# Moving weight splits, a low part, row normalisations and the last block's rows to other places in the engines' order of a transformer layer

## What was changed

It moves work in seven places. (1) Of the constants only the identity is loaded ahead of the input tiles; the first weight slice comes in four column quarters, one after every two tiles, and its first pass runs in two halves of 256 tokens. (2) In the gate passes the last chunk of the next slice is split after the probabilities' evacuation. (3) The gate-up matrix is loaded and split before the low-rank projection. (4) finish_a runs at most once after a branch product. (5) Three of the next per-layer slice's low chunks come ahead of the wait for the last product. (6) The last block's down projection uses banks 0 and 1, its rows are evacuated to y_last with an index tile of their own, and the block before is evacuated ahead of the last two weight chunks. (7) The banks of the final sums are rotated by one pair.

```diff
-        FIN_AFTER = {0: (0,), 1: (1,), 2: (2,), 4: (3,), 5: (4,), 7: (5, 6), 9: (7,)}
+        FIN_AFTER = {0: 0, 1: 1, 3: 2, 4: 3, 5: 4, 6: 5, 7: 6, 8: 7}
...
+        y_last = zn[0]
...
+        wq_ld = (ln_ld, l2_ld, z_ld, w_loaded)
...
+        def pair(t):
+            return 2 * ((t + 1) % HELD)
...
-            sp.dma_start(cst[:, :], a["cst"]).then_inc(cst_ld, 16)
+            sp.dma_start(ident, a["cst"][:, K_ID:K_ID + P]).then_inc(cst_ld, 16)
             for t in range(NT):
                 sp.dma_start(x_nat[t], tile(x, t)).then_inc(x_ld[t], 16)
-                if t == 1:
-                    sp.dma_start(raw[:, 0, 0:KC // 2, :], w_first[:, 0:KC // 2, :]).then_inc(ln_ld, 16)
-                if t == NT // 2 - 1:
-                    sp.dma_start(raw[:, 0, KC // 2:KC, :], w_first[:, KC // 2:KC, :]).then_inc(w_loaded, 16)
+                if t % 2:
+                    c = slice(t // 2 * P, (t // 2 + 1) * P)
+                    sp.dma_start(raw[:, 0, :, c], w_first[:, :, c]).then_inc(wq_ld[t // 2], 16)
+            sp.dma_start(cst[:, P:K_ALL], a["cst"][:, P:K_ALL]).then_inc(c_ld, 16)
...
-            load_slice(S_LR, cols(w_in, C_LR, P), P)
-            load_slice(S_GQ, cols(w_in, C_GQ))
-            load_slice(S_R, cols(w_in, C_R))
             sp.wait_ge(gu_one, 1)
             for r in (R_H, R_L, R_W, R_U):
                 sp.dma_start(gup[r:r + RANK, :], a["gla_gate_up"][0]).then_inc(gu_ld, 16)
...
+            load_slice(S_LR, cols(w_in, C_LR, P), P)
+            load_slice(S_GQ, cols(w_in, C_GQ))
+            load_slice(S_R, cols(w_in, C_R))
...
-            def scatter(b, k):
-                pool.wait_ge(y_st, b * 16 + 16)
-                pool.sem_inc(t_pool, 1)
-                pool.tensor_copy(idy, slots[:, bass.ds(b, 1), 1]).then_inc(idx_ok, 1)
+            def scatter(b, k, rows=y_s, at=idy):
+                if rows is y_s:
+                    pool.wait_ge(y_st, b * 16 + 16)
+                    pool.sem_inc(t_pool, 1)
+                pool.tensor_copy(at, slots[:, bass.ds(b, 1), 1]).then_inc(idx_ok, 1)
...
-                scatter(pool.snap(n_blocks + (k - 3)), n_blocks * 2 + (k - 3))
+                to = {} if k < 2 else {"rows": y_last, "at": idx}
+                scatter(pool.snap(n_blocks + (k - 3)), n_blocks * 2 + (k - 3), **to)
...
-            slice_halves(S_SQ, B_SQ, whole=(4 + NT, TL_X), after=later_x)
+            def first_pass():
+                pe.wait_ge(w_lo, 1)
+                pe.wait_ge(pj_free[0], B_SQ + 1)
+                for g in range(2):
+                    pe.wait_ge(tp_lo, 4 + 4 * (g + 1))
+                    n = slice(g * SL // 2, (g + 1) * SL // 2)
+                    for k in range(KC):
+                        for x, y in THREE:
+                            ins = pe.matmul(bank(0)[:, n], wgts[x][:, k, 0:P], acts[y][:, k, n],
+                                            start=k == 0 and (x, y) == (0, 0), stop=k == KC - 1 and x == 1)
+                ins.then_inc(pj_done[0], 1)
+            first_pass()
...
-            def down_proj(b, at=KC, midway=None):
+            def down_proj(b, at=KC, midway=None, out=5):
...
-                pe.wait_ge(y_ev, b * 2 + 2)
-                pe.sem_inc(t_pe, 1)
+                if out == 5:
+                    pe.wait_ge(y_ev, b * 2 + 2)
+                    pe.sem_inc(t_pe, 1)
...
-            down_proj(last_b, at=0)
+            down_proj(last_b, at=0, out=0)
             for t in range(HELD):
-                if t == 2:
-                    pe.wait_ge(y_ev, last_b * 2 + 4)
+                if t in (1, HELD - 1):
+                    pe.wait_ge(y_ev, last_b * 2 + (2 if t == 1 else 4))
...
-                            split(i + (S_GATE + 1), n + B_GATE)
+                            split(i + (S_GATE + 1), n + B_GATE, chunks=range(WC - 1))
...
                         func(pT_s[:, h * SL:(h + 1) * SL], bank(2 + h)).then_inc(pt_ev, 1)
+                    if j == 3:
+                        split(i + (S_GATE + 1), n + B_GATE, chunks=range(WC - 1, WC))
...
+            act.wait_ge(gu_ld, 96)
+            func(gup_op, gup.rearrange("p (k n) -> p k n", k=FC)).then_inc(gu_one, 1)
             evac_lr(0)
             split(S_GQ, B_LR)
...
-            act.wait_ge(gu_ld, 96)
-            func(gup_op, gup.rearrange("p (k n) -> p k n", k=FC)).then_inc(gu_one, 1)
...
-                    split_expert(2, b, d_h, ring_down, y_done, True, range(1, WC))
+                    split_expert(2, b, d_h, ring_down, y_done, True, range(1, 2))
                     y_out(b - 1)
+                    split_expert(2, b, d_h, ring_down, y_done, True, range(2, WC))
...
-            y_out(last_b)
+            y_out(last_b, y_last, 0)
...
-                        low(i + (S_GATE + 1))
+                        low(i + (S_GATE + 1), chunks=range(WC - 1))
...
                     dve.tensor_copy(oT_s[:, :, (j % 2) * CHUNK:(j % 2 + 1) * CHUNK], heads_of(bank(6), CHUNK)
                                   ).then_inc(ot_ev, 1)
+                    if j == 3:
+                        low(i + (S_GATE + 1), chunks=range(WC - 1, WC))
...
+            dve.wait_ge(gu_one, 2)
+            dve.tensor_tensor(gup_op[R_U:R_ALL], gup[R_U:R_ALL, :].rearrange("p (k n) -> p k n", k=FC),
+                              f(gup_op[R_U:R_ALL]), ALU.subtract).then_inc(gu_one, 1)
             lr_low(0)
             low(S_GQ)
...
+                    if (i, t) == (0, NT - 1):
+                        low(S_PG + 1, chunks=range(WC - 1))
...
                     if i == 0 and t == NT - 1:
-                        low(S_PG + 1)
+                        low(S_PG + 1, chunks=range(WC - 1, WC))
```

More of the change, by code:

```diff
@@ L63 @@
 ARENA = 24900
-CONSTS = 8 * 16
+CONSTS = 9 * 16
 TL_X = 4 + 2 * NT
@@ L886, in scatter @@
                 pool.sem_inc(t_pool, 1)
-                pool.indirect_dma_start(out=y_d, out_offset=bass.IndirectOffsetOnAxis(ap=idy, axis=0),
-                                        in_=y_s, in_offset=None,
+                pool.indirect_dma_start(out=y_d, out_offset=bass.IndirectOffsetOnAxis(ap=at, axis=0),
+                                        in_=rows, in_offset=None,
                                         bounds_check=2 * SEQ - 1, oob_is_err=False).then_inc(y_st, 16)
@@ L997, in later_x @@
                         transpose_x(NT // 2 + 2 * c + t)
-            slice_halves(S_SQ, B_SQ, whole=(4 + NT, TL_X), after=later_x)
+            def first_pass():
[10 more added lines that the diff above has]
+            first_pass()
+            later_x(0, 0)
+            for h in range(NS):
+                if h:
+                    pe.wait_ge(tp_lo, TL_X)
+                for c in range(CPS):
+                    if (h, c) == (0, 0):
+                        continue
+                    if h == 0:
+                        pe.wait_ge(w_lo, c + 1)
+                    one_pass(S_SQ, bank(c % 2), c % 2, B_SQ + 2 * h + c // 2,
+                             lambda x, k: wgts[x][:, k, c * P:(c + 1) * P],
+                             lambda x, k: acts[x][:, k, h * SL:(h + 1) * SL], False, (h, c) == (1, CPS - 1))
+                    later_x(h, c)
             slice_channels(S_SQ + 1, B_SQ + CPS)
@@ L1270, in down_proj @@
                         for x, y in THREE:
-                            ins = pe.matmul(bank(5 + h), blk[x][:, at + k, :], dw[y][:, k, h * SL:(h + 1) * SL],
+                            ins = pe.matmul(bank(out + h), blk[x][:, at + k, :], dw[y][:, k, h * SL:(h + 1) * SL],
                                             start=k == 0 and (x, y) == (0, 0), stop=k == FC - 1 and x == 1)
@@ L1307, in _ @@
             step(last_b, False, True)
-            down_proj(last_b, at=0)
-            def pair(t):
-                return 2 * (t % HELD)
+            down_proj(last_b, at=0, out=0)
             for t in range(HELD):
-                if t == 2:
-                    pe.wait_ge(y_ev, last_b * 2 + 4)
+                if t in (1, HELD - 1):
+                    pe.wait_ge(y_ev, last_b * 2 + (2 if t == 1 else 4))
                     pe.sem_inc(t_pe, 1)
@@ L1339, in split @@
             def split(s, n_last, w=SL, chunks=range(WC)):
-                if chunks[-1] == WC - 1:
-                    act.wait_ge(w_loaded, loaded(s))
-                    act.sem_inc(t_act, 1)
+                act.wait_ge(w_loaded, loaded(s))
+                act.sem_inc(t_act, 1)
                 for c in chunks:
@@ L1374, in x_tile_high, with first_high @@
                     tile_high(t, h, 2 * t + h + 5)
[L1375 to L1381, removed]
+            def first_high(c):
+                act.wait_ge(wq_ld[c], 16)
+                func(wgt_h[:, :, c * P:(c + 1) * P], raw[:, 0, :, c * P:(c + 1) * P]).then_inc(w_hi, 1)
+            for c in range(2):
+                for t in range(2):
+                    x_tile_high(2 * c + t)
+                first_high(c)
             for h in range(2):
@@ L1391, in _ @@
                             x_tile_high(NT // 2 + 2 * c + t)
+                        first_high(c + 2)
```

(30 more changed lines are left out.)

## The computation

```python
z = x @ w_in                      # columns: GLA q|k|v|gate low rank|out gate|SWA q|k|v|gate a|gate b
a = gla_mixer(...)                # 4 heads, chunks of 64, gate = logsigmoid(lr @ w_gate_up + b) / 16
b = swa_mixer(...)                # 16 q / 4 kv heads, band of 2 chunks, sinks, T5 bias
merged = sigmoid(ga + ba) * (a @ w_branch_gla) + sigmoid(gb + bb) * (b @ w_branch_swa)
x1 = layer_norm(alpha * x + merged @ w_out)
y  = hier_moe(x1)                 # top-1 group of 4, top-2 of 8 experts: silu(x w_gate) * (x w_up) @ w_down
ple = (p @ w_ple) * sigmoid(x1 @ w_ple_gate + b)
out = layer_norm(alpha * x1 + y + ple)
```

## Where the time went without the edit

| | us |
|---|---|
| median of 3 runs (1759.12 to 1761.06) | 1760.43 |
| profiled execution, its own time | 1763.9 |
| profiled execution, span | 1762.2 |
| TensorE busy (97% of the span) | 1706.0 |
| VectorE busy (60%) | 1049.1 |
| ScalarE busy (49%) | 864.7 |
| GpSimd busy (14%) | 251.5 |

### Its profile

How to read it: one execution, slowest core, us unless ns; L and a number is a source line. 1 busy time by engine, 2 the same in 40 slices (tenths; PEclk the granted TensorE clock), 3 DMA queues, 4 the chain that set the end, 5 groups by cost and what they waited for, 6 DMA issues and landing times.

```text
span 1762.2 us, 27519 instructions
## 1 busy us (share of the span) xinstructions
PE 1706.0 (97%) x8230; PEld 1381.7 (78%) x8230; DVE 1049.1 (60%) x1287; ACT 864.7 (49%) x1137; POOL 251.5 (14%) x353
## 2 busy tenths in 40 slices
PE   7999999999999999999999999999999999999995
PEld 6888888888888777678888876778888888888862
DVE  3113656651101345764355855599999999999946
ACT  3232323332222566423231311488888888888844
POOL 0012222221000000110000005031111111111100
PEclk9999999999999999999999999999999999999998
DMA  7233233322133435775234424599999999999747
GB/s 266 97 95 127 94 126 128 128 101 84 67 112 141 150 120 171 277 280 168 96 101 154 169 84 147 214 425 416 395 389 395 386 393 383 398 384 387 303 162 302
DMA packets 116684, 388.29 MB, mean 220 GB/s; under 512 B 23938, under 2 KB 31234, under 8 KB 92052
## 3 DMA queue, kind: packets, MB, share of 16 engines
q1 hardware_dynamic: 90372, 315.30, 47.7%
q0 software_dynamic: 26256, 72.25, 11.4%
HBM read 335.24 MB, written 69.07 MB: 229 GB/s over the span
## 4 chain that ended last, share of the span: by engine, by line
PE 91%; DVE 3%; DMA 3%; issue 2%; ACT 1%; SPq 0%; DVEq 0%; ACTq 0%; POOLq 0%
PE ps L923 52%; PE ps L1248 19%; PE ps L1271 10%; PE ps L1197 2%; PE ps L1188 2%; PE ps L974 1%; PE ps L1047 1%; DMA arena<-in_expert_w_up 1%; PE ps L1098 1%; PE ps L1036 1%; PE ps L1258 1%; PE ps L1112 1%; PE ps L1020 1%; DVE wgt_l L1734 1%; DMA arena<-in_x 1%
## 5 line engine op out<-in xcount | busy, mean ns | idle before, releaser
L1337 ACT ACTIVATE act_h<-arena 128x1024 fp32r (+2 forms) x292 | 293.0, 1015 | 74.7 <-PE ps L1271 36.1
L2145 DVE TENSOR_TENSOR act_l<-arena,act_h 128x1024 fp32r<-128x1024 f32 x256 | 306.1, 1222 | 19.5 <-ACT act_h L1337 11.7
L923 PE MATMUL ps<-act_h,wgt_h 128*128 128x512 f32 x736 | 291.4, 396 | 4.4 <-DVE arena L1919 1.9
L1337 ACT ACTIVATE arena<-ps 128x512 f32<-128x512 f32 (+4 forms) x259 | 142.3, 576 | 307.0 <-PE ps L923 255.6
L923 PE MATMUL ps<-act_l,wgt_h 128*128 128x512 f32 x736 | 288.4, 392 | 0.0
L923 PE MATMUL ps<-act_h,wgt_l 128*128 128x512 f32 x736 | 288.2, 392 | 0.0
L1337 ACT ACTIVATE wgt_h<-arena 128x1024 fp32r (+2 forms) x216 | 222.0, 1050 | 91.4 <-PE ps L923 74.3
L923 PE MATMUL ps<-wgt_h,act_h 128*128 128x512 f32 (+1 forms) x640 | 249.0, 389 | 1.8 <-issue 1.7
L923 PE MATMUL ps<-wgt_h,act_l 128*128 128x512 f32 (+1 forms) x640 | 243.3, 380 | 0.0
L923 PE MATMUL ps<-wgt_l,act_h 128*128 128x512 f32 (+1 forms) x640 | 242.9, 380 | 0.0
L1734 DVE TENSOR_TENSOR wgt_l<-arena,wgt_h 128x1024 fp32r<-128x1024 f32 x84 | 100.4, 1223 | 218.3 <-ACT wgt_h L1337 214.2
(11 more groups left out here) (195 smaller groups left out, 2450.4 us busy)
## 6 DMA issues: line engine op xcount, KB each, us to landing
arena<-in_expert_w_gate SPq DMA_DIRECT2D x64, 1024.0 KB
arena<-in_expert_w_up SPq DMA_DIRECT2D x64, 1024.0 KB
arena<-in_expert_w_down SPq DMA_DIRECT2D x64, 1024.0 KB
arena<-in_w_in SPq DMA_DIRECT2D x12, 2048.0 KB, 9.3
z_t<-arena POOLq DMA_DIRECT2D x56, 256.0 KB, 2.3
arena<-z_t SPq DMA_DIRECT2D x40, 256.0 KB, 3.3
arena<-y_n SPq DMA_DIRECT2D x16, 512.0 KB, 7.4
kv_n<-arena POOLq DMA_DIRECT2D x24, 256.0 KB, 2.3
```

The costliest lines, as they stand in the source:

```text
L923: ins = pe.matmul(out, left(x, k), right(y, k), start=k == 0 and (x, y) == (0, 0), stop=k == KC - 1 and x == 1)
L1337: return act.activation(out, in_, f, **kw)
L2145: dve.tensor_tensor(dst[:, w * c:w * (c + 1), :], arrived(src, m, b, slice(w * c, w * (c + 1))), f(high[:, w * c:w * (c + 1), :]), ALU.sub ...
```

## Forecast, written ahead of the run

TensorE was taken to bound the kernel, busy 1706 of 1762 us; terms 3.9 + 3.3 + 1.9 + 1.7 + 3 + 2.5 = 16.3 us, taken as 15 for possible new waits, gave 1745.5 us, range 1740.5 to 1751.

## On the chip

The edit saved 0.56% of the run time.

The changed kernel takes 1749.83 us (1749.68 to 1750.77, 3 runs) against 1760.43 us; the ratio is 0.9944 with a 95% interval of 0.9929 to 0.9959. Timed again beside the experiments it took 1748.14 us against 1760.78 us: 0.9934, 0.9915 to 0.9952. So it is 11 to 13 us faster, less than the 15 us forecast.

The account below looks back on a forecast made before the run.

Parts of the forecast that it names:

- gate-up low part: Gate-up matrix's low part, made before the low-rank projection: its early making was to win 3.3 us.
- the start: First weight slice and first pass: removed wait and fewer bytes, less a loss to narrower matmuls, taken as 3 us.
- The end: Last block: down projection to end about 4 us earlier, the scatter with it, less later loads of earlier sums; 2.5 us.
- The step that failed: Branch products: at most one finish_a per step was to free the bank in time, winning 1.9 us.
- The stall: TensorE's wait for the gate-up low part, priced at 3.3 us.
- 2 us for the bytes: At the start: about 0.7 MB less ahead of the fourth tile, at 266 GB/s some 2 us.
- 1.7 us for the wait: At the start: the wait of 1.7 us for the fourth tile's low part was to go.
- The gate passes: Gate projection: a wait of about 1.0 us, coming four times before the probabilities' evacuation, was all to go; 3.9 us.
- The per-layer slice: Second slice of the per-layer gate: three low chunks ready ahead were to win 1.7 us.
- The cost that the forecast named: At the end: loads of the earlier sums wait for the last weight chunk, split 1 to 2 us later.

## Looking back

### Why the prediction was right in the sum and wrong in a term

The forecast was 1745.5 us, a gain of 15 us within 9.5 to 20; the kernel gained 10.6 us when first timed and 12.6 us when timed again. The direction and the mechanism hold: TensorE was busy for 97% of the span, the change took away idle time in front of its matmuls, and the time fell by about what those waits were worth. One term had the wrong sign. The ledger below takes differences of matmul start times between a second trace of the old kernel (span 1758.5 us) and a trace of the changed one (1745.8 us):

| part of the change | forecast, us | in the traces, us |
|---|---|---|
| identity first, weights in quarters, split first pass | 3 | 5.0 |
| last weight chunk behind the probabilities in four gate passes | 3.9 | 3.2 |
| gate-up low part made early | 3.3 | 3.6 + 1.6 |
| one normalised tile (finish_a) at most per branch product | 1.9 | -5.4 |
| low chunks of the second per-layer gate slice | 1.7 | 0.4 |
| first expert block to the last one | 0 | 1.6 |
| the last block's rows | 2.5 | 2.7 |
| sum | 16.3, taken as 15 | 12.7 |

Its two old traces differ between themselves by 3.2 us at the start, 1.5 us in the stretch of the normalised tiles, 1.4 us in that of the per-layer gate and 1.9 us at the end, so those rows are no finer than that; in the gate passes they differ by 0.4 us, in the gate-up stretch not at all.

**The main cause of the gain** is this removed idle time: between the ledger's two traces TensorE's idle time fell from 56.1 us (1758.5 - 1702.4 busy) to 46.0 us (1745.8 - 1699.8 busy), 10.1 of the 12.7 us. The largest pieces are the gate-up low part and the start. No run isolates the first, but the stretch that holds it, from the last product of the gate passes to the last gate logits, takes 306.1 to 306.2 us in all three traces with the old order and 300.9 to 301.0 us in all seven with the new one: 5.2 us. The start is 5.0 us in the traces; with the old start put back in the changed kernel the time, on another chip, was 4.6 us longer. The end adds 2.2 to 3.2 us: put back alone, it made the changed kernel 3.2 us slower in time and its last stretch 2.2 us longer in the trace.

That the sum came out inside the range was in part luck: the start gave 2.0 us and the gate-up part 1.9 us more than their price, and 1.6 us between the first expert block and the last were not put down to the change. Without these the ledger would stand at some 7 us, below the range.

**The step that failed** said "One finish_a per step frees the bank in time: 1.9 us". It priced the old wait and did not ask whether a tile moved to an earlier step has its data and its buffer there. It did not: VectorE stood idle 9.1 us in the changed kernel for stores of earlier tiles, 8.09 and 10.06 us long in the chain. Tile 5 of the eight now stood ahead of the low parts of the next weight slice, so TensorE waited 4.9 us for them. With the old places put back and the rest of the change kept, that wait was gone, the stretch was 4.5 us shorter, and the kernel took 1744.65 us instead of 1748.14 us. When tile 5 alone went back, the next tile that came too early blocked the evacuation of a bank instead: the low parts ran at 747.90 us instead of 753.23 us, but TensorE waited 7.3 us and the kernel took 1753.24 us. So the cost is not one tile's; it is that in VectorE's order urgent work stands behind a tile whose store and loads are not done. Idle time of VectorE by itself cost nothing: for such stores it was longer with the old places, 13.5 us. The shortfall of the forecast is this term: 7.3 us between +1.9 and -5.4, offset by what others gained over their price. Of the 5.4 us, 4.5 go with the places; the other 0.9 us is less than the two old traces differ by in this stretch (301.7 and 303.2 us).

**The stall was priced without its echo.** After the wait of 3.3 us for the gate-up part, the first few of the old kernel's matmuls start close to the usual 0.23 us apart, and then eight start 0.43 us apart. The granted clock there, in the second trace of before (stretch in us, length and busy time of the engines, clock, share of the transfers, GB/s):

```profile
575.00:579.00 4.00, 4.00 (x13) 3.10 (x12) 0.69 (x1) 3.83 (x4) 0.00 (x0) 0.57 0.63 176
579.00:583.00 4.00, 4.00 (x22) 3.13 (x20) 0.00 (x0) 0.00 (x0) 0.00 (x0) 1.00 0.94 290
```

13 matmul records at a clock of 0.57, near the lower of the two levels (1.2 GHz against 2.4 GHz), then 22 at 1.00 in the same time, eight of them far narrower. Eight times 0.2 us is the 1.6 us beyond the 3.6 us of the wait. The same echo follows the old wait of 2.5 us ahead of the last down projection, of which eight matmuls start 0.43 us apart (behind the 2.5 us of the first pass in one piece there is none, its 24 matmuls take 5.72 us), and the new stall: after the wait of 4.3 us for the low parts, the clock reads 0.56 from 756 to 759 us in the changed kernel. The Trainium skill, page "TensorE: Matmul & The Clock Gate", section "What's actually happening", gives the same two rates for an idle and a busy engine; these rows agree with it.

**The start** was said to give 2 us for the bytes and 1.7 us for the wait, less something for narrower matmuls. The narrow matmuls cost nothing (48 in 5.75 us, 24 wide ones in 5.72 us), and the pass need not wait for the fourth tile. The first pass starts at 17.22 us in the second trace of the old kernel, at 14.24 us with the new loads and the pass in one piece, and at 12.17 us in the changed kernel: 3.0 us for the loads, 2.1 us for the split. By the forecast's own figures 0.7 MB at 266 GB/s is 2.6 us, not 2; from 8 to 24 us the first old trace shows 407 to 416 GB/s, by which it is 1.7 us. The first trace of before overstated this part by 3 us, since its first pass took 8.54 us where a second trace shows 5.72 us. How much of the start reaches the end is known only within limits: alone in the old kernel it was worth 2.6 us (1.4 to 5.6), and its lead of 5.4 us over the second old trace had shrunk to 2.1 us at the end; with the old start put back, the changed kernel took 4.6 us more, on another chip and with overlapping intervals.

**The gate passes** gave 3.2 us rather than 3.9, because the chunk that moved behind the output copy on VectorE delays the next softmax: TensorE waits 2.0 us in four pieces for probabilities, where it waited 1.3 us once. **The per-layer slice** gave 0.4 us in the ledger: its old wait was 1.7 us in the first trace, 0.3 us in the second and 0.9 us in the old kernel with the new start alone, so one trace was no price for it.

**The end** was right in size, but not for the whole reason given. The forecast had the last scatter start earlier because the last down projection ends earlier. In the traces with the old end the last block's rows wait for something else as well: there is one buffer of rows, and ScalarE evacuates into it only when the scatter of the block before has landed. With the end put back, that scatter took 8.16 us and landed at 1697.80 us, and the evacuation began at 1697.90 us; in three of the four old ends the chain that ended last runs through it and not through the last down projection. The scatter starts 4.3 us earlier with the changed end; the second buffer, which the forecast did not price, and the earlier evacuation of the block before have their share in that, which no run parts from that of the down projection. The cost that the forecast named, the earlier sums asked for later, shows too: TensorE waits 1.7 us for them in the changed kernel, where no such wait stood. The old end took 65.0, 66.4, 66.9 and 68.2 us after the last transposes in four traces, the changed one 63.9 to 64.7 us in six. The Trainium skill, page "DMA: Bandwidth & Descriptors", section "Issuing engines are not separate DMA queues", says that transfers of the sync engine and of gpsimd run on the same 16 engines and interleave. The traces agree: with the loads of the earlier sums issued by one and the scatter by the other, the share stands at 1.02 from 1695 to 1700 us in the trace of the changed kernel, and the scatter takes 8.32 us where it took 7.76 us. The rows' loads start only when the scatter has landed; they take 8.10 us where they took 6.99 us, and no run shows why.

**What stays open** is the 1.6 us between the first expert block and the last: the waits for the first hidden rows come to 1.0 us in some traces and 2.4 us in others, of the changed kernel with edits that do not touch it too, so it was not put down to the change. Open too is where the start's lead of 5.4 us goes on its way to the end.

### What to carry to other kernels

A step moved earlier on an in-order engine is worth its old wait only if its inputs and its output buffer are there at the new place; compare the landing of the last transfer that it waits for with the time at which it would run, and look at what stands behind it. Where one part speeds up the engine that sets the pace, helpers paced by transfers can fall behind and show as new waits. Price a wait together with the slow matmuls that may follow it (here 1.6 us on top of 3.3 us), ask whether a second wait stands right behind the one removed, and take a second trace before a wait that occurs once is used as a price.

### What the runs showed of the hardware that was not expected

The same first pass of 24 matmuls, with the same program ahead of it, took 5.72, 7.34 and 8.54 us in three traces, though the profile gives a granted clock of 1.00 for the stretch in all three. From 17 to 20 us the slowest has 6 matmul records and the fastest 12, 0.43 against 0.23 us apart. So at the very start the clock row didn't show the pace; the spacing of the matmuls did. With the new start the first pass took 5.75 to 6.01 us in six traces.
